# One output projection per layer and sequence over K=2048, and GLA decay weights split in bf16

## The edit

The first half's y goes from yT to a scratch in DRAM, piece by piece as it is made, and comes back in groups of 512 tokens. One projection per layer and sequence follows the second half: for each bank 8 matmuls over the returned y and 8 over yT, into the same bank, and one add to x. The weights of the first half's rows come through four slots of the ring. The scheduling tables of the fronts, the buffers for x and the banks of the output tiles are laid out anew. In the spatial gating half the first matmuls of u are put ahead of the last ones of z. The decay logits are computed in bf16: the weights are split into three bf16 terms, glr is projected onto 128 rows instead of 16 (eight copies), DVE turns those rows into terms of glr, and one bf16 matmul over 128 rows replaces the fp32 one.

```diff
-OUT_BANKS = {(0, 0): (0, 1, 2, 3), (0, 1): (4, 5, 6, 7), (1, 0): (2, 3, 5), (1, 1): (0, 1, 2, 3, 6)}
-GLR_BANKS = ((0, 1, 2, 3), (4, 5, 7, 3))
+OUT_BANKS = ((4, 5, 6, 7), (0, 1, 2, 3, 6))
...
-        self.M1f = cv([128], F32)
-        self.gw = cv([512], F32, part=16); self.gb4 = cv([4], F32); self.negb = cv([4], F32)
-        self.wglr = cv([8, 16], BF16); self.cst = cv([128], F32)
...
+        def oa(l, b):
+            src = d["odd_out_w" if l else "even_out_w"][0]
+            for n in range(4):
+                add(("oa", l, b, n), src[:, 2048 * n:2048 * n + 2048], (s.p_o, 32 * (2 * l + b + 1)))
...
+    def sp_spill(self, e, l, b, k):
+        s = self.s
+        g, tg = divmod(k, NG)
+        e.wait_ge(s.q_yg if l else s.d_y, 32 * b + 2 * k + 2)
+        e.dma_start(out=self.ysp[2 * l + b, tg][:, 1024 * g:1024 * g + 1024].rearrange("p (a b) -> p a b", a=2),
+                    in_=self.yT[:, 2 * g:2 * g + 2, tg * 512:(tg + 1) * 512]).then_inc(s.ysp, 16)
+    def sp_yload(self, e, O, oi):
+        s = self.s
+        l, b = divmod(O, 2)
+        tg = OUT_ORDER[l][4 * oi] // 4
+        if oi >= 2:
+            e.wait_ge(s.p_o, 32 * O + 8 * (oi - 1))
+        elif oi == 0:
+            e.wait_ge(s.ysp, 256 * (O + 1))
+        for k in range(2):
+            e.dma_start(out=self.yset[l][oi % 2][k].rearrange("p a b -> p (a b)"),
+                        in_=self.ysp[O, tg][:, 2048 * k:2048 * k + 2048]).then_inc(s.yl[oi % 2], 16)
...
+    def sp_out(self, e, O):
+        s = self.s
+        F = O + 1
+        e.wait_ge(s.d_y, 32 * (O + 1))
+        for oi in range(2):
+            self.sp_yload(e, O, oi)
         for m in range(3):
-            self.sp_load(e, l, b, h, m)
+            self.sp_load(e, O, m)
+        for i in range(5):
+            self.sp_front(e, F, i)
         for m in range(NT):
             e.wait_ge(s.d_om, 32 * O + 2 * m + 2)
             sem, _ = self.stored(O, m)
-            e.dma_start(out=self.xs[b][OUT_ORDER[l, h][m]], in_=self.xtile(O, m)).then_inc(sem, 16)
+            e.dma_start(out=self.xs[O][m], in_=self.xtile(O, m)).then_inc(sem, 16)
+            if m in (3, 7):
+                self.sp_yload(e, O, 2 + m // 4)
             if m + 3 < NT:
-                self.sp_load(e, l, b, h, m + 3)
...
-            if hp == 0:
-                self.owload(e, self.d["even_out_w"][1], 2 * b + 1)
+            else:
+                self.wload(e, ("oa", 0, b, 2)); self.wload(e, ("oa", 0, b, 3))
             for tg in range(NG):
+                if hp == 2 and tg == 2:
...
+            for n in (("pg", 1, 0), ("ada", 1, 0)) if b == 0 else (("qk", 0, 0), ("gv", 0, 0)):
+                self.wload(e, n)
...
             self.pe_half1(e, b)
-            self.pe_out(e, 0, b, 0)
             self.pe_half2(e, b)
-            self.pe_out(e, 0, b, 1)
+            self.pe_out(e, 0, b)
         for b in range(NSEQ):
             self.pe_gla(e, b)
-            self.pe_out(e, 1, b, 0)
             self.pe_sb(e, b)
-            self.pe_out(e, 1, b, 1)
+            self.pe_out(e, 1, b)
...
+        def U(n):
+            hp, tg, jo = n // 8, n // 2 % 4, n % 2
+            su, sg = (self.W[self.at[k, b, hp]] for k in ("u", "ug"))
+            e.wait_ge(s.wr[su[1]], su[2])
+            e.wait_ge(s.wr[sg[1]], sg[2])
+            if n < 3:
+                e.wait_ge(s.d_vn, NT * b + (14 if n == 0 else 16))
+            elif n == 3:
+                e.wait_ge(s.d_z, 2 * NT * (b + 1))
+            else:
+                e.wait_ge(s.d_u, 32 * b + n - 3)
+            self.pe_proj(e, banks[(2 * n) % 8], self.wring[su[1]][:, :, jo * 128:(jo + 1) * 128], tg)
+            self.pe_proj(e, banks[(2 * n + 1) % 8], self.wring[sg[1]][:, :, jo * 128:(jo + 1) * 128], tg
+                         ).then_inc(s.p_u, 1)
...
         V1(0)
         V1(1)
         for i in range(NT):
             if i + 2 < NT:
                 V1(i + 2)
+            if i == NT - 1:
+                U(0)
             V3(i)
-        e.wait_ge(s.d_z, 2 * NT * (b + 1))
-        for hp in range(4):
-            _, su, nu, _ = self.W[self.at["u", b, hp]]
-            _, sg, ng, _ = self.W[self.at["ug", b, hp]]
...
+    def pe_out_tile(self, e, l, b, m):
+        s = self.s
+        O = 2 * l + b
+        tg, cp = divmod(OUT_ORDER[l][m], 4)
+        oi = m // 4
+        obanks = OUT_BANKS[l]
         nb = len(obanks)
         if m == 0:
-            e.wait_ge(s.ow, self.ow_need(O))
-        if l == 1 and h == 1:
-            e.wait_ge(s.d_ysb, 32 * (b + 1) - {3: 3, 0: 2, 2: 1, 1: 0}[tg])
-        else:
-            e.wait_ge(s.d_y if l == 0 and h == 0 else s.q_y if l == 0 else s.q_yg, 32 * b + 26 + 2 * tg)
+            for k in range(4):
+                _, slot, need, _ = self.W[self.at["oa", l, b, k]]
+                e.wait_ge(s.wr[slot], need)
+        if m % 4 == 0:
+            e.wait_ge(s.yl[oi % 2], 32 * (2 * O + oi // 2 + 1))
         for ci in range(2):
             n, c = 2 * m + ci, 2 * cp + ci
             if n >= nb:
                 e.wait_ge(s.d_om, 32 * O + n - nb + 1)
             else:
-                self.pe_out_first(e, l, b, h, n)
+                self.pe_out_first(e, l, b, n)
+            for j in range(8):
+                e.matmul(self.banks[obanks[n % nb]][:, :], self.oa_block(l, b, j)[:, c * 128:(c + 1) * 128],
+                         self.yset[l][oi % 2][j // 4][:, j % 4, :], start=(j == 0), stop=False)
+        if m == 0:
+            e.wait_ge(s.ow, 32 * (O + 1))
+        if l == 1:
+            e.wait_ge(s.d_ysb, 32 * (b + 1) - {3: 3, 0: 2, 2: 1, 1: 0}[tg])
+        else:
+            e.wait_ge(s.q_y, 32 * b + 26 + 2 * tg)
+        for ci in range(2):
+            n, c = 2 * m + ci, 2 * cp + ci
             for j in range(8):
...
-        for m in range(EARLY if last else 0, NT):
-            self.pe_out_tile(e, l, b, h, m)
-            if F is not None:
-                for i in LATE_SQ.get(m, ()) if last else (m + FAHEAD,):
-                    if i < NT:
-                        self.pe_norm(e, F, i)
-        if last:
+    def pe_out(self, e, l, b):
+        for m in range(EARLY if l else 0, NT):
+            self.pe_out_tile(e, l, b, m)
+            if 2 * l + b < 3:
+                for i in FRONT_SQ[l].get(m, ()):
+                    self.pe_norm(e, 2 * l + b + 1, i)
+        if l == 1:
             self.pe_last_norm(e, b, NT - 1)
...
-                mm = e.matmul(banks[GLR_BANKS[b][tg]][0:16, :], self.wglr[:, kc, :], self.hT[:, kc, tg * 512:(tg + 1) * 512],
+                mm = e.matmul(banks[GLR_BANKS[b][tg]][:, :], self.wglr[:, kc, :], self.hT[:, kc, tg * 512:(tg + 1) * 512],
...
-            e.wait_ge(s.a_glr, 4 * b + (tg if h == 0 else 3) + 1)
+            e.wait_ge(s.d_g3, 8 * b + 2 * (tg if h == 0 else 3) + 2)
             if r >= 1:
                 e.wait_ge(s.a_e1, rg)
             if r >= 3:
                 e.wait_ge(s.a_nl, rg - 2)
-            e.matmul(banks[0][:, :], self.gw[0:16, h * 128:(h + 1) * 128], self.glrT[0:16, tg * 512:(tg + 1) * 512],
+            e.matmul(banks[0][:, :], self.gws[:, h * 128:(h + 1) * 128], self.glr3[:, tg * 512:(tg + 1) * 512],
...
+        def rest(tg):
+            e.wait_ge(s.a_glr, 4 * b + tg + 1)
+            e.tensor_tensor(self.glrR[tg], banks[GLR_BANKS[b][tg]][:, :], self.glr3[:, tg * 512:(tg + 1) * 512], op=ALU.subtract
+                            ).then_inc(s.d_gr, 1)
+        def terms(tg):
+            g = self.glr3[:, tg * 512:(tg + 1) * 512]
+            R = self.glrR[tg]
+            e.wait_ge(s.d_gr, 4 * b + tg + 1)
+            e.tensor_copy(g[96:128, :], R[96:128, :]).then_inc(s.d_g3, 1)
+            e.tensor_copy(g[32:64, :], R[32:64, :])
+            e.wait_ge(s.d_g3, 8 * b + 2 * tg + 1)
+            e.tensor_tensor(g[96:128, :], R[96:128, :], g[96:128, :], op=ALU.subtract).then_inc(s.d_g3, 1)
```

More of the change, by code:

```diff
@@ L135, in alloc @@
         self.abias = sb("abias", [128, 2, 24], F32)
+        self.gwr = self.junk[0:16, :].bitcast(F32)
+        s0, s1 = (v[0:16, :].bitcast(BF16) for v in self.sg)
+        self.gwt = [s0[:, 0:512], s0[:, 512:1024], s1[:, 0:512]]
         self.scT = sb("scT", [128, 8, NSEQ], BF16)
@@ L180, in alloc @@
         self.rmask = cv([512], F32)
-        self.glrT = cv([S], F32, part=16)
+        self.glr3 = cv([S], BF16)
+        self.glrR = [cv([512], F32) for _ in range(NG)]
         self.e1 = cv([512], F32); self.sp = cv([512], F32); self.Bc = cv([512], F32); self.rsb = cv([512], F32)
@@ L321, in weights @@
         for b in range(NSEQ):
[L322 to L327, removed]
-                else:
-                    pg(b, g)
-                    for n in range(3):
-                        ada(1, 3 * g + n)
+            if b == 0:
+                for g in range(1, 3):
+                    wa(g)
+                    pg(0, g)
+                    ada(0, 7 + g)
+                wa(3)
+                ada(0, 10)
+                pg(0, 3)
+                ada(0, 11)
+            else:
+                for n in range(12):
```

(108 more changed lines are left out.)

482 lines of the change are left out of this document (225 added, 257 removed).

## The program it belongs to

```python
def even_layer(x, c, norm_g, ada_w, ada_b, in_w, pool_w, pool_scale, sgu_norm_g, sgu_w, sgu_b, out_w):
    h, gate_res = ada_modulate(x, c, norm_g, ada_w, ada_b)
    a, u, v, gate = _split(h @ in_w, EVEN_SIZES)
    ya = pool_mixer(a, pool_w, pool_scale)
    yb = spatial_gating(u, v, sgu_norm_g, sgu_w, sgu_b)
    y = jnp.concatenate([ya, yb], axis=-1) * jax.nn.silu(gate)      # 2048 columns
    return x + gate_res * (y @ out_w)

def odd_layer(x, c, norm_g, ada_w, ada_b, in_w, gate_w, gate_b, gla_norm_g, out_w):
    h, gate_res = ada_modulate(x, c, norm_g, ada_w, ada_b)
    gq, gk, gv, glr, sq, sk, sv, gate = _split(h @ in_w, ODD_SIZES)
    log_a = jax.nn.log_sigmoid((glr @ gate_w + gate_b).astype(jnp.float32)) / GLA_TAU   # glr has 16 columns
    yc = rmsnorm(gla(gq, gk, gv, log_a), gla_norm_g)                # 1024 columns
    yd = stick_breaking(sq, sk, sv)                                  # 1024 columns
    y = jnp.concatenate([yc, yd], axis=-1) * jax.nn.silu(gate)
    return x + gate_res * (y @ out_w)

def reference(x, c, ...):          # x (16, 2048, 1024), float32
    for each of the 2 layers: x = even_layer(...) or odd_layer(...)
    return rmsnorm(x, final_g)
```

## The kernel as it stood

| | before |
|---|---|
| time, median of 3 | 2522.24 us (2513.69 to 2661.22) |
| the profiled execution: its own time, its span | 2516.51 us, 2514.7 us |
| PE busy | 2283.9 us (91%) |
| DVE busy | 1530.7 us (61%) |
| ACT busy | 1172.2 us (47%) |
| POOL busy | 967.9 us (38%) |
| the chain that ended last | PE 69%, DMA 14%, ACT 7%, issue 5% |
| output matmuls (L1056) on PE | 461.8 us, x2004 |
| output adds (L1859) on DVE | 173.9 us, x240 |
| stores and loads of x in scratch | x96 and x120, 512 KB each |

### Profiler output for the unedited kernel

The page is one execution under the profiler, slowest core; times in us unless marked ns, Lnnn a source line. Parts: engine busy times, 40 slices in busy tenths (PEclk is TensorE's granted clock), DMA queues, the critical chain, the costliest instruction groups (busy, mean ns, idle before and its releaser), DMA issues.

```text
span 2514.7 us, 47558 instructions; the slowest of 8 cores (2484.6 to 2514.7 us)
## 1 busy us (share of the span) xinstructions
PE 2283.9 (91%) x15531; PEld 1293.5 (51%) x15792; DVE 1530.7 (61%) x1681; ACT 1172.2 (47%) x2155; POOL 967.9 (38%) x726
## 2 busy tenths in 40 slices
PE   3799999899999989999799999986999889999987
PEld 1244844344484434656346666542565536666653
DVE  1874631577463145554358998867455427988876
ACT  3630321433032144666146666644666406666653
POOL 2410023210002332333138888732233306888860
PEclk9799999999999999999899999998999999999999
DMA  9467261794726084210657897686131085887765
GB/s 193 97 127 195 80 159 18 231 213 76 203 75 160 17 236 150 49 37 1 181 149 129 127 142 124 128 233 207 44 60 26 21 256 98 136 138 125 122 150 209
DMA packets 352539, 321.99 MB, mean 128 GB/s; under 512 B 290720, under 2 KB 290848, under 8 KB 352304
## 3 DMA queue, kind: packets, MB, share of 16 engines
q1 hardware_dynamic: 329600, 240.78, 37.3%
q0 software_dynamic: 22704, 78.16, 19.1%
HBM read 258.63 MB, written 67.11 MB: 130 GB/s over the span
## 4 chain that ended last, share of the span: by engine, by line
PE 69%; DMA 14%; ACT 7%; issue 5%; DVE 2%; POOL 1%; SPq 0%; ACTq 0%; DVEq 0%; POOLq 0%
PE bank L881 21%; PE bank L1288 12%; PE bank L1056 8%; DMA xs_scratch<-arena 6%; PE bank L1274 5%; PE bank L1124 5%; PE bank L1305 4%; PE bank L975 4%; PE bank L1322 4%; DMA arena<-xs_scratch 3%; DMA wr<-ada_w 2%; PE bank L1111 1%; DMA arena<-x 1%; DMA wr<-pool_waT 1%; PE bank L859 1%
## 5 line engine op out<-in xcount | busy, mean ns | idle before, releaser
L1974 DVE TENSOR_TENSOR_SCAN arena<-arena,bank 128x2048 f32<-128x2048 f32 (+15 forms) x256 | 603.1, 2405 | 104.2 <-ACT arena L1653 104.2
L755 POOL TENSOR_TENSOR arena<-arena 128x2176 bf16<-128x2176 f32 x128 | 488.3, 3815 | 285.7 <-DVE arena L1974 283.5
L881 PE MATMUL bank<-hT,wr 128*128 128x512 bf16 x2476 | 573.9, 382 | 12.5 <-ACT hT L1460 4.5
L1056 PE MATMUL bank<-yT,ow 128*128 128x512 bf16 x2004 | 461.8, 385 | 25.0 <-DVE arena L1859 21.5
L1653 ACT ACTIVATE arena<-bank 128x512 f32<-128x512 f32 (+3 forms) x640 | 337.2, 539 | 215.7 <-PE bank L1305 135.7
L881 PEld LDWEIGHTS bank<-hT,wr 128*128 128x128 bf16 x2560 | 250.9, 99 | 299.0 <-issue 18.1
L1288 PE MATMUL bank<-hT,wr 128*128 128x512 bf16 x1476 | 381.4, 380 | 5.9 <-ACT tt L1681 2.4
L1056 PEld LDWEIGHTS bank<-yT,ow 128*128 128x128 bf16 x2048 | 201.2, 99 | 277.5 <-issue 50.7
L1859 DVE SCALAR_TENSOR_TENSOR arena<-bank,abT,arena 128x512 f32<-128x512 f32 x240 | 173.9, 748 | 255.8 <-PE bank L1056 96.6
L1288 PEld LDWEIGHTS bank<-hT,wr 128*128 128x128 bf16 x1536 | 144.9, 98 | 156.3 <-issue 5.3
L1305 PE MATMUL bank<-arena 128*128 128x512 bf16 (+3 forms) x592 | 201.2, 346 | 23.5 <-ACT arena L1645 12.4
(11 more groups left out here) (151 smaller groups left out, 2840.1 us busy)
## 6 DMA issues: line engine op xcount, KB each, us to landing
arena<-xs_scratch SPq DMA_DIRECT2D x120, 512.0 KB, 7.8
xs_scratch<-arena SPq DMA_DIRECT2D x96, 512.0 KB, 6.7
wr<-odd_in_w POOLq DMA_DIRECT2D x56, 512.0 KB, 8.2
arena<-x SPq DMA_DIRECT2D x51, 512.0 KB, 7.9
wr<-even_in_w POOLq DMA_DIRECT2D x32, 512.0 KB, 9.9
wr<-ada_w POOLq DMA_DIRECT2D x24, 512.0 KB, 14.9
out<-arena SPq DMA_DIRECT2D x24, 512.0 KB, 3.0
ow<-even_out_w POOLq DMA_DIRECT2D x8, 1024.0 KB, 26.7
```

Of the source, the lines that this page charges most:

```text
L755: e.tensor_tensor(self.w[m % 3], self.P[m % NP][:, 1:PW + 1], self.P[m % NP][:, 0:PW], op=ALU.subtract).then_inc(s.q_w, 1)
L881: mm = e.matmul(pb[:, :], w[:, kc, :], self.hT[:, kc, tg * 512:(tg + 1) * 512], start=(kc == 0), stop=(kc == 7))
L1056: mm = e.matmul(self.banks[obanks[n % nb]][:, :], self.ow[:, j, c * 128:(c + 1) * 128], self.yT[:, j, tg * 512:(tg + 1) * 512], start=(j = ...
L1974: e.tensor_tensor_scan(row, row, bass.AP(one.tensor, one.offset, [[512, 128], [0, hi - lo]]), 1.0, op0=ALU.mult, op1=ALU.mult).then_inc(s. ...
```

## Expected

The prediction took matmuls to bound the kernel, PE being busy 91% of the span. Five gains less costs, 81 - 15 = 66 us, gave 2452 us, 8 times in 10 between 2418 and 2497 us.

## Measured

The kernel now needs 4.2% less time.

The kernel after takes 2412.53 us (median of 4) beside 2518.38 us before (median of 4): ratio 0.9577, 95% interval 0.9545 to 0.9609, about 106 us less. The forecast was 2452 us (2418 to 2497).

What follows compares the result with a forecast made beforehand.

Steps and rivals of the forecast that it cites:

- Fp32 decay matmuls become bf16: Decay logits in GLA: 64 fp32 matmul instructions, 36.9 us, become 32 bf16 ones taking 7, so 30 us go.
- The norms inside the even projections stop waiting for ScalarE, thanks to longer tiles: Even projections with a norm inside: idle of 9.1 and 11.4 us, mostly on ScalarE's squares, nearly goes, 15 us.
- The projections after GLA lose their waits for x: Projections after GLA: 8.8 us idle each on output adds vanishes, a few us of edge refilling replace it, 10 us.
- The odd projection with both norms, thanks to longer tiles: Odd projection with both norms: two thirds of 31.5 us idle go, the last four tiles' tail stays, 18 us.
- The reordered u matmuls: Spatial gating: 8.4 us idle per sequence, cut by putting u matmuls earlier, 8 us gained.
- Costs: Set against the gains: the split of glr on VectorE and weights that can be loaded only late, 15 us together.
- The split of glr: Start of GLA: making the terms of glr on VectorE costs 3 us twice.
- Late weights: Output projections: weights can be loaded only when the projection gives back its four ring slots, costing about 9 us.
- the clock of 0.87: Odd projection with both norms: the clock at which it idles 31.5 us, stated without a gain of its own.

## Review

### Why the prediction was wrong

The direction was right, the size was not: 66 us were forecast and 106 came, so that the 2412.5 us lie below the range of 2418 to 2497 us.

The main cause of the gain is that the output projections had been paced by the transfers of x. The change does away with half of the loads and stores of x, moves y out and back for a quarter of the bytes that x had, and puts twice the matmuls over the transfers that stay. Before, the adds of these projections waited 159 us for loads of x, at 248 to 278 GB/s; after, 5 us. With only the stores of x by the first projection of each pair and its loads by the second cut to a quarter, the kernel before went from 2521.3 to 2473.4 us: 48 of the 106 us, without any change of tiles or order. The other way round, doubling the stores of x in the kernel after cost 27 us. And leaving out half of that kernel's output matmuls, 221 us of work, saved 110 us at most.

The second cause, in the odd layer's projection that carries the next norm and the final norm, is the longer tile itself. There PE idled 31.5 us before and 28.0 us with the traffic cut, but 11.4 us after; with half the output matmuls left out of the kernel after and the projections' loads cut to a quarter, it idled 26.2 us.

Step by step, with what the forecast had put on each:

- *Fp32 decay matmuls become bf16: 30 us.* This step failed. The matmul records did shrink, from 36.9 to 12.5 us, where the forecast had 7 left. But GLA's loop was also held by VectorE, and the terms of glr put a wait of 12.9 us on PE. With the fp32 logits put back alone the two GLA stretches grew by 3.1 and 2.6 us and the kernel by about 8 us, within the uncertainty of the two ratios. Busy time on PE counts as saved only where no other engine fills the hole. The first GLA stretch did gain 9.1 us from before to after (244.7 to 235.6), but with fp32 logits in the new kernel it took 238.7, so 6.0 of these 9.1 us have another source. The second gained nothing: 235.7 us before, 236.5 after, 239.1 with fp32 logits.
- *The norms inside the even projections stop waiting for ScalarE, thanks to longer tiles: 15 us.* Mis-sized, and the cause misread. All idle time of the even projections, 27.2 us, went down to 1.7. PE's wait names ScalarE's squares, and the forecast stopped there; the squares had waited for tiles of x. When only traffic was cut in the kernel before, the second sequence's stretch went from 73.6 to 62.0 us with ScalarE's work unchanged, and the idle time of all four stretches to 2.3 us. The transfers had been given no term of their own.
- *The projections after GLA lose their waits for x: 10 us net.* Right in kind, 16.1 us of idle went (8.8 and 7.3, where the forecast had taken 8.8 for each), and the refilling at edges that was set against it is hardly seen.
- *The odd projection with both norms, thanks to longer tiles: 18 us.* Right in mechanism and about right for idle time: 31.5 to 11.4 us, 20.1 less. The last projection, which has only the final norm, kept its tail: 13.8 us idle before, 14.9 after. In length this and the step before were mis-sized most: together 28 us were forecast, and the odd layer's projections became 54.6 us shorter, 35.1 us of it idle time and 19.5 us busy time of PE.
- *The reordered u matmuls: 8 us.* Mis-sized. Undone alone they cost 6.5 and 7.1 us in the two stretches, a little over half of it waits and the rest matmuls at the lower clock behind the gap. Both stretches together are 24.4 us shorter than before.
- *Costs: 15 us.* The split of glr cost 12.9 us of waits against 6 forecast. Late weights, 9 us forecast, show as one wait of 4.6 us; and stick-breaking idles 3.6 us more (36.6 to 40.2 us), where PE now waits 11.8 us for transposed tiles and before 0.4.
- *Left out: the clock.* The forecast took the time of all other matmuls as fixed and named the clock of 0.87 without pricing it. PE's busy time apart from the decay matmuls fell by 25.8 us (2247.0 to 2221.2) for the same matmuls. The slowest core's mean granted clock rose from 0.970 to 0.981, that of the spatial gating stretches from 0.98 and 0.99 to 1.00, that of the odd projection with both norms from 0.87 to 0.96. That all of the 25.8 us are the clock's is argued, not shown; that a gap costs beyond its length is shown by the u matmuls put back, where PE was busy 3.1 us more in a stretch for the same matmuls, besides 4.0 us more of idle time, and the granted clock was 0.50 for 6.8 us behind the longest wait. The Trainium skill, in "TensorE: Matmul & The Clock Gate", section "HAM oscillation", tells of matmul bursts too short for the DMA wait between them, after each of which the array starts again at the lower clock. The trace agrees where half the output matmuls were left out: in one projection PE waited up to 8.2 us at a time for ScalarE's squares, which waited for tiles of x, at the longest of these waits the granted clock fell to 0.50 for 6.8 us, and its mean was 0.91 instead of 1.00.

The misses partly cancel: with the decay part at the 8 us that it was worth, the same sum would have given 44 us, further still from the 106.

What stays open: of the 106 us, 48 are shown to be traffic, 14 the order of u and z, and 6 to 8 the decay part. The remaining 36 us or so were not isolated. The long tile in the odd projection with both norms is about 17 us of them, an estimate from its idle time of 28.0 us with the traffic cut and 11.4 us after. The rest may be the clock behind these gaps, fewer stretch edges, and a reordered gate computation on ScalarE in GLA (PE's waits of 3.6 us ahead of the fp32 matmul in the first sequence are gone with fp32 logits too).

### What to carry to other kernels

When PE's wait names an engine, look up what that engine's instruction had waited for, and read the DMA share of that stretch: at 0.85 to 0.92 and 248 to 278 GB/s, fewer bytes between two halves of a projection were worth 48 us, and the one reordering that was undone alone 14. Do this stretch by stretch: PE's waits ahead of a norm's sums went with the transfers in the even layer and stayed without them in the odd layer's projection with both norms, where longer tiles took them away. Price a short gap on PE with the lower clock behind it. And before counting a cheaper matmul as gain, read the other engines' idle time in its loop: here 24 us of PE time were worth 6 to 8.

### What the runs showed of the hardware

- With all matmuls of u behind the last of z in the kernel after, a turn with 4.9 us of scattered waits, the longest 2.45 us, made its stretch 6.5 us longer, and 7.1 us in the other sequence; the granted clock was 0.50, the level of 1.2 GHz, for 6.8 us behind the longest wait, and had a mean of 0.98 in them instead of 1.00.
- The DMA engines of a core were busy 0.85 to 0.92 of the time with 248 to 278 GB/s, mostly in tiles of 512 KB, while all 8 cores ran. A rise from 0.67 and 0.64 to 0.80 busy in the even layer's projections and from 0.67 and 0.48 to 0.75 and 0.65 in the odd layer's, with the stores doubled in the kernel after, came with 25 us more in these four: more traffic cost time well before 1.0.
- An fp32 matmul over 16 rows and 512 columns took two records of 657 ns; over 128 rows in bf16, one of 392 ns.
